# Scaling after the first up projection instead of before it, with four unsplit pairs of units, and reordered instruction lists in both mixers

## What was changed

The halves of the first up projection are made of x * gain, without the norm's factor; the factor is applied by VectorE to the result of each pair (`scale_pair`), and the matmul of the sum of squares stands between blocks 6 and 7 of the first two units. Units 0, 1 and 2 are split during the output projection of the mixer. The unsplit pair 0 becomes a split one, and pairs 3, 8, 14 and 20 become unsplit; their result is read by `scale_pair` out of PSUM. Both lists of the mixers get another order.

```diff
--- before.py
+++ after.py
@@ -89,34 +89,34 @@
 GT = T // P
 NG = UP // GT
 WHOLE_KC = KC // GT
-WHOLE_PAIRS = (0,)
+WHOLE_PAIRS = (3, 8, 14, 20)
 WHOLE = ([U_UP0 + 2 * i + k for i in WHOLE_PAIRS for k in range(2)] + [U_UP1 + GT * i + GT - 1 for i in range(2, NG)]
          + list(range(U_DN1, U_END)))
 
 
 SEQ0 = """
-hf0 hh0 hl0 lf0 u0:0-1 hh1 sq0 hl1 hf1 lf1 u1:0-1 u0:1-2 u1:1-2 sq1 add1 hh2 hh3 hl2 hl3 u0:2-3 u1:2-3 u1:3-4 u0:3-4
-hi0 lo0 sq2 add2 hh4 hl4 hh5 hl5 hi1 lo1 u0:4-5 u1:4-5 u0:5-6 sq3 add3 sq4 hh6 hh7 hl6 hl7 u0:6-7 u1:5-6 u0:7-8
-u1:6-7 u1:7-8 add4 hi2 lo2 add5 u2:0-8 sq5 sq6 add6 hi3 sq7 hi4 lo3 add7 ssq root rinv u3:0-8 lo4 u4:0-8 be4.0 hi5
-lo5 lo6 ae0 hi6 hi7 ae1 lo7 z0 be4.1 be4.2 be4 hi8 gt u5:0-2 sig0 gtc lo8 gz gabs z1 u5:2-3 left0 turn0 u5:3-6 u5:6-8
-cp0 glog u6:0-4 sig1 ae5 gs u6:4-8 gexp ae6 left1 z2 gd sig2 gkd lo9 hi9 turn1 z3 gdec hi10 lo10 left2 u7:0-3 sig3
-u7:3-8 left3 u8:0-8 hi11 hi12 u9:0-8 cp1 turn2 hi13 lo11 u10:0-8 be10.0 be10.1 u11:0-5 be10.2 be10 hi14 pv0 lo12 lo13
-lo14 u11:5-8 cp2 turn3 ae11 hi15 u12:0-3 cp3 lo15 oh0 ol0 pv1 u12:3-8 oh1 u13:0-8 hi16 u14:0-8 hi17 u15:0-8 hi18 lo16
-ol1 lo17 be15.0 be15.1 be15.2 be15 u16:0-4 hi19 gkv0 lo18 u16:4-8 gst0 lo19 u17:0-2 hi20 ae16 u17:2-8 gkv1 lo20
-u18:0-3 ae17 hi21 z4 lo21 gst1 u18:3-8 sig4 hi22 z5 u19:0-1 ae18 left4 lo22 u19:1-8 sig5 u20:0-1 ae19 go0 left5 turn4
-goc0 gsq0 lo23 gnm0 u20:1-2 cp4 hi23 gn0 gln0 u20:2-7 turn5 cp5 go1 pv2 goc1 gsq1 gn1 oh2 u20:7-8 gln1 u21:0-3 ae20
-ol2 z6 u21:3-8 sig6 u22:0-6 hi24 hi25 u22:6-8 z7 sig7 left6 ae21 gnm1 hi26 ae22 turn6 u23:0-6 lo24 silu0 u23:6-8
+hf0 hh0 hl0 lf0 hh1 sq0 hf1 hl1 lf1 u0:0-1 u1:0-1 u0:1-2 u1:1-2 sq1 add1 hh2 hh3 hl2 hl3 u0:2-3 u1:2-3 u1:3-4 u0:3-4
+hi0 lo0 sq2 add2 sq3 hh4 hl4 hh5 hl5 hi1 lo1 u0:4-5 u1:4-5 u0:5-6 add3 sq4 hh6 hh7 hl6 hl7 u0:6-7 u1:5-6 u0:7-8
+u1:6-7 u1:7-8 add4 hi2 lo2 add5 u2:0-8 sq5 sq6 add6 hi3 sq7 hi4 add7 lo3 ssq root lo4 rinv u3:0-8 u4:0-8 be4.0 hi5
+lo5 ae0 hi6 hi7 ae1 lo6 lo7 z0 be4.1 be4.2 be4 hi8 gt u5:0-2 sig0 gtc lo8 left0 gz gabs z1 u5:2-3 turn0 u5:3-6 u5:6-8
+cp0 glog u6:0-4 sig1 ae5 u6:4-8 gs gexp ae6 left1 z2 gd sig2 gkd left2 lo9 hi9 turn1 z3 gdec hi10 left3 lo10 u7:0-3
+sig3 u7:3-8 u8:0-8 hi11 hi12 u9:0-8 cp1 turn2 hi13 lo11 u10:0-8 be10.0 be10.1 u11:0-5 be10.2 be10 hi14 pv0 lo12 lo13
+lo14 u11:5-8 cp2 turn3 ae11 hi15 u12:0-3 cp3 oh0 ol0 lo15 u12:3-8 pv1 hi16 oh1 u13:0-8 u14:0-8 hi17 u15:0-8 hi18 lo16
+ol1 lo17 be15.0 be15.1 be15.2 be15 u16:0-4 hi19 u16:4-8 gkv0 lo18 lo19 gst0 u17:0-2 hi20 ae16 u17:2-8 gkv1 lo20
+u18:0-3 ae17 hi21 z4 lo21 gst1 u18:3-8 sig4 hi22 u19:0-1 z5 left4 ae18 lo22 u19:1-8 sig5 u20:0-1 ae19 go0 gsq0 left5
+turn4 goc0 gnm0 lo23 u20:1-2 cp4 hi23 gn0 gln0 u20:2-7 turn5 cp5 go1 pv2 goc1 gsq1 oh2 u20:7-8 gn1 gln1 u21:0-3 ae20
+ol2 z6 u21:3-8 sig6 u22:0-6 hi24 hi25 u22:6-8 z7 sig7 ae21 gnm1 left6 hi26 ae22 turn6 u23:0-6 lo24 silu0 u23:6-8
 left7 u24:0-6 cp6 hi27 ae23 gow0 turn7 lo25 lo26 u24:6-8 cp7 goh0 hi28 pv3 ae24 gol0 lo27 silu1 gow1 lo28 goh1 oh3
 gol1 ol3
 """.split()
 
 
 SEQ1 = """
-u109 hi117 u110 lo117 hi118 u111 lo118 hi119 u112 lo119 hi120 u113 lo120 hi121 u114 lo121 hi122 ssq lo122 u115
-root u116 hi123 inv u117 lo123 qe0 qe1 hi124 qt0 ke0 qt1 qc0 hi125 u118 qc1 lo124 lo125 s0 hi126 ke1 lo126 s1
-sm0 exp0 xt sm1 u119 pr0 exp1 t0 u120 tc0 pr1 hi127 lo127 t1 ve tc1 pv0 hi128 pv1 lo128 oh ol u121 hi129 u122
-lo129 hi130 u123 lo130 hi131 u124 lo131 hi132 u125 xe0 lo132 ht0 sq0 u126 hh0 base hi133 hl0 u127 hi134 lo133
-u128 hi135 lo134 hi136 xe1 lo135 ht1 sq1 hh1 lo136 rms hl1 rtok
+u109 u110 hi117 hi118 u111 lo117 lo118 hi119 u112 lo119 hi120 lo120 hi121 u113 ssq u114 lo121 hi122 u115 lo122 root
+u116 inv u117 lo123 qe0 hi123 qe1 hi124 qt0 qc0 ke0 qt1 hi125 u118 lo124 qc1 s0 ke1 s1 sm0 lo125 exp0 hi126 xt u119
+pr0 sm1 pr1 lo126 hi127 exp1 t0 u120 lo127 lo128 ol t1 tc0 ve hi128 tc1 pv0 pv1 oh u121 hi129 u122 lo129 hi130 u123
+lo130 xe0 sq0 hi131 u124 hi132 u125 lo131 hl0 lo132 xe1 base ht0 u126 hh0 hi133 u127 hi134 lo133 u128 ht1 lo134 sq1
+hh1 hi135 hi136 rms hl1 lo135 lo136 rtok
 """.split()
 
 
@@ -140,6 +140,10 @@
 
 def raw_slot(u):
     return u % RAW0 if u < U_X else (RAW0 + u - U_X) % RAW
+
+
+def wholes_to(i):
+    return sum(k <= i for k in WHOLE_PAIRS)
 
 
 def splits_to(u):
...
@@ -504,8 +509,8 @@
 
 
         OUT0_SPLITS = {0: (U_S, U_S + 1), 2: (U_S + 2,), 4: (U_S + 3,)}
-        BEFORE_NORM1 = range(U_UP0, U_UP0 + 2)
-        AFTER_NORM1 = range(U_UP0 + 2, U_UP0 + AHEAD)
+        UP0_EARLY = {3: U_UP0 + 0, 4: U_UP0 + 1, 6: U_UP0 + 2}
+        UP0_LATER = range(U_UP0 + len(UP0_EARLY), U_UP0 + AHEAD)
 
         SPLIT = [u for u in range(U_END) if u not in WHOLE]
 
...
@@ -779,35 +785,31 @@
                 hi(u)
             for c in range(KC):
                 act.wait_ge(x_updated, c + 1)
+                gained_hi(1, c)
                 square_block(1, c, x[:, c, NORM_X[1]])
-            for u in BEFORE_NORM1:
+                s.activation(xn[:, c, :], x[:, c, NORM_X[1]], ACT.Copy, scale=gain_at(1, c)).then_inc(xn_ready, 1)
+                if c in UP0_EARLY:
+                    hi(UP0_EARLY[c])
+            for u in UP0_LATER[0:2]:
                 hi(u)
             roots(1)
-            for c in range(KC):
-                act.wait_ge(xn_ready, c + 1)
-                s.activation(h_hi[:, c, :], xn[:, c, :], ACT.Copy).then_inc(hi_ready, 1)
             s.activation(warm[:, :], eps_col[:, :], ACT.Gelu_apprx_tanh)
-            for u in AFTER_NORM1:
+            for u in UP0_LATER[2:3]:
                 hi(u)
 
             def up_low(i):
 
-                act.wait_ge(unit_done, U_UP0 + 2 * i + 2)
+                if i not in WHOLE_PAIRS:
+                    act.wait_ge(unit_done, U_UP0 + 2 * i + 2)
                 if i in WHOLE_PAIRS:
-
-                    if i:
-                        act.wait_ge(u_summed, i)
-                    if i >= 2:
-                        act.wait_ge(conv2, 2 * (i - 1))
-                    s.activation(us[i % 2][:, :, :], ps[:, pair_banks(i), 0:WIN0], ACT.Copy).then_inc(u_summed, 1)
                     return
                 if i >= 2:
-                    act.wait_ge(u_summed, i - 1)
+                    act.wait_ge(u_scaled, i - 1)
                 s.activation(u_lo[i % 2][:, :, :], ps[:, pair_banks(i), WIN0:2 * WIN0], ACT.Copy).then_inc(u_half, 1)
 
             def mid(i):
 
-                act.wait_ge(u_summed, i + 1)
+                act.wait_ge(u_scaled, i + 1)
                 if i >= 2:
                     act.wait_ge(ylo_ready, i - 1)
                 for k in range(2):
@@ -822,10 +824,13 @@
                 act.wait_ge(y_mul, i + 1)
                 s.activation(y_hi[:, i, :], cv[i % 2][:, 1, :], ACT.Copy).then_inc(yhi_ready, 1)
 
+            up_low(0)
+            for u in UP0_LATER[3:]:
+                hi(u)
             for i in range(FC):
                 hi(U_UP0 + 2 * i + AHEAD)
-                up_low(i)
                 if i:
+                    up_low(i)
                     gelu(i - 1)
                 hi(U_UP0 + 2 * i + AHEAD + 1)
                 mid(i)
@@ -1113,35 +1118,39 @@
                 x_add(c, c % 4, U_OUT0 + c + 1, slice(0, WIN0))
                 if c >= 2:
                     add_square(1, c - 1)
+                if c:
+                    h_lo_part(1, c - 1)
+                if c - 1 in UP0_EARLY:
+                    lo(UP0_EARLY[c - 1])
+            h_lo_part(1, KC - 1)
             add_square(1, KC - 1)
-            for u in BEFORE_NORM1:
+            for u in UP0_LATER[0:2]:
                 lo(u)
             inverses(1)
-            dve.wait_ge(rinv_ready, 2)
-
-            def norm1_lo(c):
-                dve.wait_ge(hi_ready, KC + c + 1)
-                v.tensor_tensor(h_lo[:, c, :], xn[:, c, :], h_hi[:, c, :].bitcast(F32), ALU.subtract).then_inc(lo_ready, 1)
-
-            for c in range(KC):
-                v.scalar_tensor_tensor(xn[:, c, :], x[:, c, :], gain_at(1, c), rinv[:, 0:WIN0], ALU.mult,
-                                       ALU.mult).then_inc(xn_ready, 1)
-                if c:
-                    norm1_lo(c - 1)
-            norm1_lo(KC - 1)
-            for u in AFTER_NORM1:
+            for u in UP0_LATER[2:3]:
                 lo(u)
 
             def up_sum(i):
 
                 if i in WHOLE_PAIRS:
                     return
-                dve.wait_ge(u_half, sum(k not in WHOLE_PAIRS for k in range(i + 1)))
+                dve.wait_ge(u_half, i + 1 - wholes_to(i))
                 if i:
-                    dve.wait_ge(u_summed, i)
+                    dve.wait_ge(u_summed, i - wholes_to(i))
                 if i >= 2:
                     dve.wait_ge(conv2, 2 * (i - 1))
                 v.tensor_tensor(us[i % 2][:, :, :], ps[:, pair_banks(i), 0:WIN0], u_lo[i % 2][:, :, :], ALU.add).then_inc(u_summed, 1)
+
+            def scale_pair(i):
+                summed = ps[:, pair_banks(i), 0:WIN0] if i in WHOLE_PAIRS else us[i % 2][:, :, :]
+                if i in WHOLE_PAIRS:
```

(62 more changed lines are left out.)

## The program it belongs to

```python
def rms_norm(x, g):
    y = x * lax.rsqrt(jnp.mean(x * x, axis=-1, keepdims=True) + EPS)
    return y * g

def conv_ffn(h, w_up, conv_w, conv_b, w_down):     # w_up 1024 x 5632, w_down 2816 x 1024
    u = h @ w_up
    up = jnp.pad(u, ((0, 0), (CONV_WIDTH - 1, 0), (0, 0)))
    c = conv_b + sum(up[:, i:i + T] * conv_w[i] for i in range(CONV_WIDTH))   # width 3
    g, val = jnp.split(c, 2, axis=-1)
    return (jax.nn.gelu(g) * val) @ w_down

for layer in range(DEPTH):
    h = rms_norm(x, norm_mix[layer])
    x = x + (mixer_gla_sb if layer == 0 else mixer_swa)(h, ...)
    h = rms_norm(x, norm_ffn[layer])
    x = x + conv_ffn(h, ...)
return rms_norm(x, norm_final)
```

## Baseline

| | |
|---|---|
| median of 3 runs | 492.17 us (491.93 to 493.51) |
| profiled execution, its own time | 491.95 us |
| its span, slowest core | 490.0 us |
| spans of the 8 cores | 486.7 to 490.0 us, granted clock 0.979 to 0.989 |
| PE busy | 462.4 us, 94% |
| DVE busy | 347.6 us, 71% |
| ACT busy | 322.8 us, 66% |
| DMA, mean | 208 GB/s, 101.73 MB |

### One profiled run, no edit

The page is one execution under the profiler, slowest core; times in us unless marked ns, Lnnn a source line. Parts: engine busy times, 40 slices in busy tenths (PEclk is TensorE's granted clock), DMA queues, the critical chain, the costliest instruction groups (busy, mean ns, idle before and its releaser), DMA issues.

```text
span 490.0 us, 7670 instructions; the slowest of 8 cores (486.7 to 490.0 us)
## 1 busy us (share of the span) xinstructions
PE 462.4 (94%) x2847; PEld 378.5 (77%) x2847; DVE 347.6 (71%) x619; ACT 322.8 (66%) x538; POOL 19.1 (4%) x40
## 2 busy tenths in 40 slices
PE   7999899999999887999999999999996999999994
PEld 6977688788788886899999999999685555555431
DVE  4775662326927867999999998878896579887312
ACT  6748934233489716888888886655776599886322
POOL 5001110000203000000000000000000000000000
PEclk8899999999999998999999999999999799999998
DMA  8994122232211698998755565999995484999940
GB/s 231 335 310 152 37 93 87 95 118 82 94 44 44 194 327 316 310 336 249 214 147 174 151 177 163 256 343 344 326 327 187 144 249 157 313 319 333 341 161 21
DMA packets 30871, 101.73 MB, mean 208 GB/s; under 512 B 3489, under 2 KB 4658, under 8 KB 30834
## 3 DMA queue, kind: packets, MB, share of 16 engines
q1 hardware_dynamic: 30466, 100.37, 64.8%
q10 hardware_dynamic: 368, 0.87, 0.7%
HBM read 100.96 MB, written 0.26 MB: 207 GB/s over the span
## 4 chain that ended last, share of the span: by engine, by line
PE 76%; DVE 11%; ACT 6%; issue 3%; POOL 1%; DMA 1%; POOLq 0%; ACTq 0%; SPq 0%; DVEq 0%
PE ps L1327 22%; PE ps L1320 10%; PE ps L1321 10%; PE ps L1322 10%; PE ps L1329 10%; DVE w_lo L973 4%; PE ps L1711 4%; PE ps L1564 3%; ACT w_hi L664 2%; POOL sbG L641 1%; DVE rinv L995 1%; DMA w_raw<-w_mix 1%; PE ps L1405 1%; PE ps L1471 1%; PE ps L1681 1%
## 5 line engine op out<-in xcount | busy, mean ns | idle before, releaser
L973 DVE TENSOR_TENSOR w_lo<-w_raw,w_hi 128x1024 fp32r<-128x1024 f32 (+2 forms) x160 | 179.8, 1152 | 56.0 <-ACT w_hi L664 55.7
L664 ACT ACTIVATE w_hi<-w_raw 128x1024 fp32r<-128x1024 f32 (+2 forms) x160 | 155.2, 997 | 46.3 <-PE ps L1322 39.6
L1327 PE MATMUL ps<-h_parts,w_hi 128*128 128x388 f32 x336 | 98.7, 364 | 2.0 <-DVE us L1144 1.1
L1329 PE MATMUL ps<-h_parts,w_lo 128*128 128x194 f32 x336 | 85.3, 254 | 0.0
L1327 PEld LDWEIGHTS ps<-h_parts,w_hi 128*128 128x128 f32 x336 | 63.4, 189 | 2.7 <-DVE us L1144 1.4
L1329 PEld LDWEIGHTS ps<-h_parts,w_lo 128*128 128x128 f32 x336 | 64.3, 191 | 0.0
L1327 PE MATMUL ps<-y,w_hi 128*128 128x384 f32 x176 | 50.5, 361 | 0.0
L1329 PE MATMUL ps<-y,w_lo 128*128 128x192 f32 x176 | 44.0, 250 | 0.0
L1320 PE MATMUL ps<-w_hi,h_parts 128*66 128x512 f32 (+1 forms) x102 | 41.8, 410 | 0.0
L1320 PE MATMUL ps<-h_hi,w_hi 128*128 128x194 f32 (+1 forms) x112 | 38.2, 341 | 2.5 <-DVE w_lo L1022 2.5
L1321 PE MATMUL ps<-w_lo,h_parts 128*66 128x512 f32 (+1 forms) x102 | 38.4, 377 | 0.0
(11 more groups left out here) (250 smaller groups left out, 780.9 us busy)
## 6 DMA issues: line engine op xcount, KB each, us to landing
w_raw<-w_up SPq DMA_DIRECT2D x88, 512.0 KB, 8.2
w_raw<-w_mix SPq DMA_DIRECT2D x51, 512.0 KB, 9.0
w_raw<-w_down SPq DMA_DIRECT2D x22, 512.0 KB, 9.0
w_raw<-w_down SPq DMA_DIRECT2D x16, 384.0 KB, 3.6
w_raw<-w_down SPq DMA_DIRECT2D x16, 320.0 KB, 3.0
xv<-xT SPq DMA_DIRECT2D x3, 512.0 KB, 8.0
w_raw<-w_mix SPq DMA_DIRECT2D x4, 256.0 KB, 6.3
x<-xT SPq DMA_DIRECT2D x2, 388.0 KB, 12.2
```

The costliest lines, as they stand in the source:

```text
L664: s.activation(w_hi[split_slot(u)][:, 0:cols], w_raw[raw_slot(u)][:, 0:cols], ACT.Copy).then_inc(w_hi_ready, 1)
L973: v.tensor_tensor(w_lo[split_slot(u)][:, 0:cols], w_raw[raw_slot(u)][:, 0:cols], w_hi[split_slot(u)][:, 0:cols].bitcast(F32), ALU.subtract ...
L1327: mm(ps[:, bank, 0:2 * n], w[0], hi_lo.rearrange("p a t -> p (a t)"), start=first, stop=False, skip_group_check=True)
L1329: return mm(ps[:, bank, 0:n], w[1], hi_lo[:, 0, :], start=False, stop=last, skip_group_check=True)
```

## Expected

TensorE was taken as the bound almost everywhere, VectorE nearly as full in the first up projection. Gains of 7.6 and about 2 us, less 3 to 5 and 1 us, plus 1.5 to 2 us for orders: 485.3 us (482.0 to 488.7).

## Measured

Change in run time: -1.6%.

The changed kernel takes 484.87 us (median of 4 runs, 483.67 to 486.0) against 492.44 us, a ratio of 0.9844 with an interval of 0.9824 to 0.9864: 7.6 us less. The kernels' times in this text are medians of executions in which neither half of the chip (cores 0 to 3, cores 4 to 7) ran long at a lower granted clock than the other. The profiled execution took 483.67 us, its slowest core 481.7 us.

A forecast was written before the change was run, and what follows sets the result against it.

The forecast's parts named there:

- Sign: Whole kernel: faster by over 0.3%, chance 0.93; within 0.3%, 0.04; slower by over 0.3%, 0.03.
- main mechanism: Between output projection and first up projection: the serial chain of norm, root, reciprocal and scaling leaves TensorE's path.
- the gap: TensorE from 181.9 to 194.75 us: 12.85 us for work split units do in 5.2 us, 7.6 us gained.
- Whole units: First up projection: a whole unit takes 2.7 to 3.0 us; four whole pairs add 3 to 5 us on TensorE.
- The waits behind the gap: First up projection after 194.75 us: about 2 us more gained from splits that came late.
- The sum for the stage: Output projection's end through first up projection: gains less costs leave about 5 us gained.
- The 1 us of waits for VectorE: First up projection: some 2 us more VectorE work, counted as 1 us of waits.
- Its chief way to a loss: VectorE behind in every pair, waits up to 5 us, whole units 3 us or more, orders worth nothing: about 493.5 us.
- The mixer orders: Both mixers: scores and softmax move forward on VectorE, where TensorE stands 6.2 of 40 us; 1.5 to 2 us gained.

## Looking back

### Why the prediction was right, and where its steps missed

The forecast was 485.3 us (482.0 to 488.7 us); 484.87 us was measured. Sign, size and main mechanism were right. Several terms of the sum had a wrong size or place, partly with errors that cancel, and the condition on which the whole gain depends was not said.

**The main cause, as forecast.** In the kernel before, TensorE stood or worked thinly from 181.9 to 194.75 us while the norm of the up projection was made step by step. With the factor applied to the result, the projection starts from unnormalised halves, and the first up matmul follows 0.09 us after the last one of the output projection. The stage from the output projection's end to the first down matmul went from 112.9 to 107.5 us on the median core. With the two old mixer orders put back, the late factor and the whole pairs alone took 488.4 us against 492.8 us. With only the matmul of the sum of squares moved ahead of the 14 first blocks, the kernel took 488.6 us, 3.8 us more: TensorE then waited 3.8 us, lost some 2 us more to a lower granted clock behind the wait, and got small waits back later.

**What the gap was made of.** The prediction counted the 12.85 us from 181.9 to 194.75 us against 5.2 us for the same work in split units, 7.6 us gained. Of the 12.85 us, 5.0 us were waits of TensorE (1.64, 2.46 and 0.89 us). The whole pair of the kernel before took 7.3 us, where a whole pair now takes 5.15 to 5.23 us; its blocks became ready one by one and the granted clock was 0.79 from 186 to 194 us, and how much each of the two cost was not separated.

**Whole units were priced too high.** The prediction put a whole unit at 2.7 to 3.0 us and the four whole pairs at 3 to 5 us (its own figures give up to 5.4 us: 8 x (3.0 - 2.32)). Two whole units took 5.23 us in the first whole pair and 5.15 us in the others, so eight cost at most 8 x (2.61 - 2.34) = 2.2 us more than split ones. The Trainium skill, page "FP8 and Floating Point Precision", section "TensorE Precision Notes", says that true FP32 takes four passes through the array; 8 blocks x 4 passes x 194 columns at 2.4 GHz are 2.59 us as an estimate from that page, and the trace, at a granted clock of 1.00, agrees with its 2.58 to 2.61 us.

**The waits behind the gap were counted too high.** About 2 us had been booked as gained from splits that came late afterwards. Between 194 and 210 us TensorE stood 1.9 us in the kernel before, but 0.75 us of this lay before 194.75 us and so was in the 12.85 us already. What was left was one wait of 1.1 us, for a summed pair.

**The sum for the stage came out near by errors that cancel.** The prediction had 7.6 us for the gap and about 2 us for waits after it as gain, 4 us (the middle of 3 to 5) for whole units and 1 us for waits for VectorE as cost: 4.6 us net, said as about 5 us. With the measured sizes, the 0.9 us wait at the first whole pair among them, the terms give 7.6 + 1.1 - 2.2 - 0.9 = 5.6 us, and the stage gained 5.4 us. The 1 us of waits for VectorE was thus right.

**The whole pairs decide whether anything is gained.** The prediction set the 22 scalings against what the whole pairs take off VectorE, six splits and three sums, and had VectorE end up with some 2 us more work. Its chief way to a loss was a VectorE that falls behind TensorE in every pair; it did not say that this is what happens without the whole pairs. With pairs 3, 8, 14 and 20 split again, everything else as in the change, the kernel took 494.7 us, no better than the kernel before at 492.8 us, and the stage 115.6 us instead of 112.9 us. VectorE's round per pair was 5.20 us there against TensorE's 4.68 us. With the scalings left out as well (the norm's factor then applied nowhere), it took 483.4 us. The ledger of the stage is an estimate from start-to-start times in that all-split kernel:

| us | VectorE | TensorE |
|---|---|---|
| 22 split pairs | 22 x 5.20 = 114.4 | 22 x 4.68 = 103.0 |
| one whole pair instead | -(2 x 1.14 + 0.59) = -2.87 | +2 x 0.27 = +0.54 |
| with four | 102.9 | 105.1 |

Four whole pairs bring VectorE just under TensorE, and the longer of the two sums falls from 114.4 to 105.1 us. The same four pairs added to the kernel before, where nothing is scaled late, made it 493.5 us against 492.9 us: there they are only a cost.

**The mixer orders were sized too low and put in the wrong place.** 1.5 to 2 us had been expected, argued from the second mixer, where TensorE stood 6.2 of 40 us. The orders alone took 489.5 us against 492.8 us, 3.3 us. The stage times put this in the first mixer: TensorE reached the output projection 2.6 us sooner than in the kernel with the old orders and the late factor, and that projection took 19.2 us instead of 19.7 us. The second mixer and the second up projection took 118.1 us in the change and 117.9 us before. There the waits only changed places: TensorE's wait for the first probabilities grew from 1.6 to 2.3 us and that for the mixer's output fell from 2.2 to 1.6 us (core 0).

### What to carry to other kernels

A per-token factor commutes with a matmul over the features, so it can be moved behind it; the gain is what TensorE stood for, and blocks that don't need the sum of squares must be at hand to cover it. The factor is then paid once per output tile on the engine that drains it, so compare that engine's round per tile with TensorE's before and after: the move that took 5.4 us off its stage added 2.7 us to it when VectorE's round was 5.20 us against TensorE's 4.68 us. Work with two ways to be done, here split or whole, can be mixed to level two engines: take the form that is dearer for one engine and cheaper for the other until the two sums meet. By the ledger, three such pairs would leave the longer sum at 105.8 us, four at 105.1 us and five at 105.7 us; with the late factor, only none and four were run.

### What the runs showed of the hardware

- A gap between matmuls costs clock as well. In the kernel before, with waits of 1.64 and 2.46 us in the gap, the granted clock was 0.79 from 186 to 194 us; with the sum of squares moved ahead and a wait of 3.8 us, it was 0.76 and 0.81 in the two stretches of 8 us from 178 us, and eight blocks of two matmuls took 0.53 to 0.54 us each where they take 0.29 us at 1.00. That is 1.2 GHz in place of 2.4 GHz for a part of the time. In the change it is 1.00 in both stretches.
- The cost of it differs from core to core. With the sum of squares moved ahead, all eight cores waited 3.8 us, but four took 111.2 us for the stage, and four 111.9 to 112.3 us with a lower mean clock over the run (0.971 to 0.978 against 0.978 to 0.982).
- Where VectorE set the length of the stage, the lower clock of TensorE cost nothing. With every pair split, five cores had 0.72 to 0.89 from 186 to 194 us and three had 1.00; the stage took 115.6 to 115.7 us on all.
- A VectorE instruction that waits, through a semaphore, for the result of the one just ahead starts later: the scaling started 0.59 us after the sum that it reads, while the split behind it, which needs nothing of it, started 0.48 us after the scaling, though both instructions last 0.55 to 0.56 us.
- The scaling of 388 columns took 551 ns when it read PSUM and 561 ns when it read SBUF. The Trainium skill, page "VectorE: DVE Perf Modes", section "The TRN2 errata — SBUF-src ops pay a fixed extra latency per instruction", gives (N + 151) / 0.96 ns for an fp32 tensor_tensor add of N columns; for N = 388 that is an estimate of 561 ns. The trace agrees with 561 ns for the scaling from SBUF, and at N = 1024 with 1220 ns for a split against 1224 ns.
